# Class entries with branch hints on three engines, and a weight ring of nine units in place of seven

## The chip, the cores and the metric

The kernel runs on one core of a Trainium2 chip (trn2). The metric is the device time of one execution in microseconds, taken as the median of several runs. The engines are TensorE (PE, with its weight loads as PEld), VectorE (DVE), ScalarE (ACT), GpSimd (POOL) and SyncE (SP), which here issues most DMAs.

## The reference

Two decoder layers over 256 tokens of width 1024, all in float32. Each layer is a token mixer (attention heads of several kinds) and a feed-forward part, each wrapped in a modulated norm before and a gated norm after. The change lies in the last feed-forward part, a mixture of eight experts of which each token uses two, and in the last residual behind it:

```python
def swiglu(t, w_gate, w_up, w_down):
    return (jax.nn.silu(t @ w_gate) * (t @ w_up)) @ w_down

def moe(h, router_w, router_b, w_gate, w_up, w_down):
    ...
    logits = jnp.dot(t, router_w, preferred_element_type=F32) + router_b.astype(F32)
    top_val, top_idx = lax.top_k(logits, TOP_K)
    top_w = jax.nn.softmax(top_val, axis=-1)
    gates = jnp.sum(jax.nn.one_hot(top_idx, N_EXPERTS, dtype=F32) * top_w[..., None], axis=1)
    out = jnp.zeros_like(t)
    for e in range(N_EXPERTS):
        out = out + gates[:, e:e + 1].astype(t.dtype) * swiglu(t, w_gate[e], w_up[e], w_down[e])
    return out.reshape(b, s_len, d)
...
        x = x + gate[:, None, :] * rmsnorm(y, ffn_post_g[layer])
```

The gate and up weights of an expert are 1024 x 3584, the down weights 3584 x 1024: 44.0 MB for each expert, 352 MB for all.

## The kernel before

The kernel is written by hand for each engine, with semaphores. The mixers, the dense feed-forward part and the router come first and are not touched. What follows is the expert stage, which starts at about 676 us of the span and ends with the program.

**Classes.** Only an expert's own tokens are computed. The router counts them, and each expert gets one of six classes (`CLASSES`, line 60): one tile of up to 32 tokens ("quad", class 0), of up to 64 ("pair", class 1), of up to 128 ("full", class 2), or two tiles, full with quad (class 3), full with pair, full with full. A quad or pair tile multiplies raw float32 weights with its tokens as the stationary operand (lines 1117 and 1159). A full tile splits weights and tokens into a high and a low part (`w_hi` by ACT, line 1505; `w_lo` by DVE, line 1951) and makes three products of each (lines 1108 to 1110 and 1149 to 1151).

**The loop over the experts.** `expert_loop` (line 307) is run by PE, ACT and DVE, each with its own copy: at the head the engine loads the class of expert e, compares it with 0 to 4 and branches to that class's code. The six class bodies stand one behind another in the order of their numbers, class 0 right behind the head, and each holds the whole work on an expert. At its end it branches back to the head. A hint for this way back (`mark_branch_hint_location`, `branch_hint`) stands at the start of the body.

**The work of one expert.** 14 blocks of 256 hidden columns. PE makes gate and up of block 0 (`gate_up(0)`, line 1180), then for each block b gate and up of b + 1, the down product of b and the turn of b + 1. Before block 0, DVE adds the previous expert's scattered output to y (`add_scattered`, line 1938); PE waits for it ahead of the first turn. ACT makes `x_hi` (line 1535) and the first two `w_hi`, DVE the raw tokens `x_raw` (line 1988), `x_lo` (line 1984) and the first two `w_lo`. At the end ACT and DVE copy the down products (lines 1556 and 2013) and PE scatters them to the token rows (line 1202).

**The weights.** SP brings them in units of 1 MB, two DMAs each, in a fixed order: `UNIT_KINDS` (line 62) has 42 units for each expert, a and b (the two halves of gate and up of a block) and d (the down rows of a block): a0 b0 a1 b1 d0 a2 b2 d1 and so on, at the end a13 b13 d12 d13. Unit i goes to slot i mod 7 of a ring of seven (`MOE_RING`, line 56). Before it issues a unit, SP waits until PE has used the slot's last unit, the one seven units earlier (`moe_free`, line 522, then `moe_load`, line 527). SP works strictly in this order, across the border between experts: unit 6 of the next expert waits for d13, the last of the old one, and unit 7 of the next for its a0.

```python
        with sp.Fori(0, NE - 1) as e:
            for i in range(MOE_RING, MOE_UNITS + MOE_RING):
                moe_free(e, i)
                moe_load(e + i // MOE_UNITS, i % MOE_UNITS)
```

**x and the gate row.** `x_sb` (line 141) holds the residual. In the expert stage nobody touches it from the norm ahead of the router (line 1242 on ACT, 1593 on DVE) to the last residual. `gate_row` (line 147) gets its final value at line 1611 and is first used at line 2048, behind the last expert; `post_row` is not used after line 1611.

## Time and profile before

| | us |
|---|---|
| runs | 1776.87, 1782.36, 1790.5 |
| median | 1782.36 |
| profiled execution | 1790.5 |
| its span in the profile | 1788.7 |

The profile shows the execution of 1790.5 us: the span reaches from the first to the last instruction on the engines, and the 1.8 us beside it lie around it. Times in the views count from the span's start. An idle time is told with what ended it: another engine's instruction, a DMA, or "issue", where the engine waited for nothing that the profile shows. The mean granted clock of TensorE is 0.908 of full speed.

### The profile page before, as it was taken

To read this page: it belongs to the slowest core of one execution; us is meant where nothing else is said; L and a number is where in the kernel's file an instruction comes from. 1 tells how busy PE (TensorE), PEld (TensorE's weight loads), DVE (VectorE), ACT (ScalarE), POOL (GpSimd) and SP (SyncE) were. 2 spreads that over 40 slices of the span, in tenths; PEclk is the share of its full clock that TensorE was granted. 3 is DMA by queue.
4 is the path that set the end of the run, shared out by engine and by line. 5 is a ranking of instruction groups with operands and counts; after the bars stand their busy time and mean duration, and the time that the engine had idled before them with its cause. 6 is when DMAs were issued, how large, how long until landed. Compare 5 with 4: busy or idle time off the path is not lost.

```text
span 1788.7 us, 21913 instructions
## 1 busy us (share of the span) xinstructions
PE 1594.3 (89%) x7916; PEld 1001.4 (56%) x7917; DVE 676.8 (38%) x851; ACT 602.9 (34%) x860; POOL 178.4 (10%) x121
## 2 busy tenths in 40 slices
PE   4998999999996999887779999788999898899875
PEld 2753778887883674333236665334666443588432
DVE  0133456675104242010046564005665300688202
ACT  1103434433005322111145553115555211677211
POOL 0002039894002000000000000000000000000000
PEclk8988989999998599996789999768999999999877
DMA  9777077786546037999997676998776699999996
GB/s 351 260 238 259 1 260 250 265 266 195 185 156 221 24 118 243 374 372 373 376 313 255 234 248 233 375 374 300 236 255 229 213 371 374 344 356 355 346 374 239
DMA packets 349801, 483.42 MB, mean 270 GB/s; under 512 B 16565, under 2 KB 303879, under 8 KB 349703
## 3 DMA queue, kind: packets, MB, share of 16 engines
q1 hardware_dynamic: 330560, 433.51, 70.5%
q0 software_dynamic: 10368, 37.75, 6.0%
q10 hardware_dynamic: 8775, 10.77, 1.8%
q8 instruction: 71, 1.16, 0.3%
q14 instruction: 27, 0.22, 0.0%
HBM read 480.90 MB, written 4.22 MB: 271 GB/s over the span
## 4 chain that ended last, share of the span: by engine, by line
PE 62%; SPq 20%; DMA 6%; issue 4%; DVE 4%; ACT 3%; ACTq 1%; POOL 0%; DVEq 0%; PEldq 0%
SPq L542 13%; SPq L536 6%; PE ps L736 6%; PE ps L1117 5%; PE ps L727 5%; PE ps L1108 4%; PE ps L1110 4%; PE ps L1109 4%; PE ps L1159 3%; PE ps L1149 2%; PE ps L911 2%; DMA ring<-in_moe_w_up 2%; PE ps L913 2%; PE ps L912 2%; PE ps L1151 2%
## 5 line engine op out<-in xcount | busy, mean ns | idle before, releaser
L1117 PE MATMUL ps<-ring,ada_bg 128*32 128x512 f32 (+1 forms) x1344 | 242.2, 696 | 53.5 <-DMA ring<-in_moe_w_up 38.7
L1951 DVE TENSOR_TENSOR w_lo<-ring,w_hi 128x2048 fp32r<-128x2048 f32 x108 | 247.2, 2292 | 112.5 <-ACT w_hi L1505 112.4
L1505 ACT ACTIVATE w_hi<-ring 128x2048 fp32r<-128x2048 f32 x108 | 206.3, 1914 | 75.1 <-PE ps L1110 75.1
L1966 DVE TENSOR_TENSOR ada_bg<-ps,g_silu 128x64 f32<-128x64 f32 (+1 forms) x98 | 23.9, 244 | 503.2 <-ACT g_silu L1522 503.2
L1159 PE MATMUL ps<-ring,ada_bg 128*32 128x512 f32 (+1 forms) x672 | 122.9, 683 | 38.8 <-DMA ring<-in_moe_w_down 34.9
L1134 PEld LDWEIGHTS ps<-k_fold,ada_bg 128*128 128x128 f32 x784 | 110.0, 213 | 78.4 <-issue 54.9
L1513 ACT ACTIVATE ada_bg<-ps 128x512 f32<-128x512 f32 x98 | 57.8, 590 | 271.3 <-PE ps L1117 271.3
L1117 PEld LDWEIGHTS ps<-ring,ada_bg 128*32 128x32 f32 (+1 forms) x1344 | 51.4, 127 | 169.6 <-issue 88.2
L1108 PE MATMUL ps<-w_hi,x_hi 128*128 128x512 f32 x336 | 137.2, 408 | 7.9 <-DVE w_lo L1951 7.9
L1109 PE MATMUL ps<-w_hi,x_lo 128*128 128x512 f32 x336 | 132.9, 396 | 0.0
L1110 PE MATMUL ps<-w_lo,x_hi 128*128 128x512 f32 x336 | 132.7, 395 | 0.0
L1753 DVE TENSOR_TENSOR w_lo<-ring,w_hi 128x2048 fp32r<-128x2048 f32 x31 | 99.7, 3215 | 60.5 <-ACT w_hi L1350 60.5
L1134 PE MATMUL ps<-k_fold,ada_bg 128*128 128x32 f32 (+1 forms) x784 | 116.9, 296 | 3.5 <-ACT ada_bg L1513 3.5
L1522 ACT ACTIVATE g_silu<-ps 128x64 f32<-128x64 f32 (+1 forms) x98 | 23.4, 239 | 251.9 <-PE ps L1134 251.9
L1108 PEld LDWEIGHTS ps<-w_hi,x_hi 128*128 128x128 f32 x336 | 64.0, 191 | 46.0 <-issue 17.6
L1159 PEld LDWEIGHTS ps<-ring,ada_bg 128*32 128x32 f32 (+1 forms) x672 | 25.0, 123 | 114.4 <-issue 100.2
L727 PE MATMUL ps<-hT,ring 128*128 128x256 f32 x384 | 83.7, 380 | 0.8 <-DVE hT L1617 0.8
L1350 ACT ACTIVATE w_hi<-ring 128x2048 fp32r<-128x2048 f32 x31 | 59.6, 1924 | 67.5 <-PE ps L913 67.5
L604 POOL TENSOR_TENSOR ada_bg<-ada_bg,ada_w 128x1024 f32<-128x1024 f32 x21 | 79.4, 3782 | 1.6
L727 PEld LDWEIGHTS ps<-hT,ring 128*128 128x128 f32 x384 | 72.8, 190 | 11.6 <-DVE hT L1617 1.4
L1110 PEld LDWEIGHTS ps<-w_lo,x_hi 128*128 128x128 f32 x336 | 64.3, 191 | 14.2
L1109 PEld LDWEIGHTS ps<-w_hi,x_lo 128*128 128x128 f32 x336 | 64.4, 192 | 12.3
(314 smaller groups left out, 2393.9 us busy)
## 6 DMA issues: line engine op xcount, KB each, us to landing
ring<-in_moe_w_gate SPq DMA_DIRECT2D x192, 512.0 KB, 8.3
ring<-in_moe_w_up SPq DMA_DIRECT2D x192, 512.0 KB, 9.3
ring<-in_moe_w_down SPq DMA_DIRECT2D x192, 512.0 KB, 7.7
ada_w<-in_ada_w POOLq DMA_DIRECT2D x44, 512.0 KB, 4.4
ring_extra<-in_moe_w_gate SPq DMA_DIRECT2D x32, 512.0 KB, 5.7
ring_extra<-in_moe_w_up SPq DMA_DIRECT2D x32, 512.0 KB, 6.5
ring_extra<-in_moe_w_down SPq DMA_DIRECT2D x32, 512.0 KB, 8.2
ring<-in_ada_w SPq DMA_DIRECT2D x24, 512.0 KB, 8.2
```

Source lines behind the costliest of these rows:

```text
L536: sp.dma_start(r[:, k:k + 1, :], src[:, k:k + 1, :]).then_inc(s, 16)
L542: sp.dma_start(r[:, :, j * FB:(j + 1) * FB], src).then_inc(s, 16)
L727: last = mm(ps[:, bank, i * S:(i + 1) * S], w[:, k, i * P:(i + 1) * P], hT[:, k, :], start=(k == 0), stop=(k == KT - 1))
L736: last = mm(ps[:, bank, c * UCOL:(c + 1) * UCOL], lhs[:, k, c * P:(c + 1) * P], w[:, k, :], start=(k == 0), stop=(k == KT - 1))
L1108: mm(ps[:, c, :], xh, w_hi[t][:, q], start=(k == 0), stop=False)
L1109: mm(ps[:, c, :], xl, w_hi[t][:, q], start=False, stop=False)
L1110: last = mm(ps[:, c, :], xh, w_lo[t][:, q], start=False, stop=(k == KT - 1))
L1117: last = mm(ps[row:row + w, c, :], x_raw[:, k, 0:w], m_slot(units[t])[:, q], start=(k < tiles), stop=(k >= KT - tiles))
L1134: last = mm(ps[:, 2 + c, i * w:(i + 1) * w], gu_sb[:, i * P:(i + 1) * P], fold, start=True, stop=True)
L1159: last = mm(ps[row:row + w, 4 + 2 * c + n, :], h_raw[:, i * w:(i + 1) * w], m_slot(i0)[:, i * D + n * 512:i * D + (n + 1) * 512], start=(b ...
L1505: do(w_hi[t][:], m_slot(i)[:], ACT.Copy).then_inc(m_w_hi, 1)
L1951: v.tensor_tensor(w_lo[t][:], m_slot(i)[:], w_hi[t][:].bitcast(F32), ALU.subtract).then_inc(m_w_lo, 1)
```

## The change

The change has two parts.

**Entries.** The start of each class (PE's `gate_up(0)`, ACT's `x_hi` and first two `w_hi`, DVE's `x_raw`, `x_lo` and first two `w_lo`) is taken out of the class's body into an entry of its own. The six entries stand one behind another, right behind the head; the bodies, without these starts, follow behind all entries. The head branches to the entry, the entry to the body. A hint for the body stands at the start of the entry. The hint for the way back to the head moves from the start of the body to its last three blocks. It is done on PE, ACT and DVE alike.

**Ring.** Two slots are added: slot 7 lies in `x_sb`, slot 8 in the gate and post rows, which become one tensor. Units 7, 17, 27 and 36 of each expert use slot 7, units 8, 19 and 29 slot 8, and all others the seven old slots in turn. A unit's slot was mostly used nine units before; for units 2 to 6 of an expert it is still seven, and units 7 and 8 take slots that unit 36 and unit 29 of the old expert left. So that the space is free, SP stores x to DRAM after the last residual ahead of the stage and the final gate row once it is ready, then loads units 7 and 8 of the first expert. Behind the last unit it loads both back. DVE waits for them ahead of line 2048's product.

```diff
+MOE_SLOTS = 9
+SLOT_OF = {i: MOE_RING + j for j, uses in enumerate(((7, 17, 27, 36), (8, 19, 29))) for i in uses}
+for _i in range(MOE_UNITS):
+    SLOT_OF.setdefault(_i, (_i - sum(1 for _j in SLOT_OF if _j < _i and SLOT_OF[_j] >= MOE_RING)) % MOE_RING)
+SLOT_USERS = [[i for i in range(MOE_UNITS) if SLOT_OF[i] == slot] for slot in range(MOE_SLOTS)]
...
-    gate_row = sb("gate_row", [P, D])
-    post_row = sb("post_row", [P, D])
+    gate_post = sb("gate_post", [P, 2 * D])
+    gate_row, post_row = gate_post[:, 0:D], gate_post[:, D:2 * D]
...
+    m_ring += [x_sb[:].rearrange("p c d -> p (c d)"), gate_post]
 
     def m_slot(i):
-        return m_ring[i % MOE_RING]
+        return m_ring[SLOT_OF[i]]
...
-    def expert_loop(eng, who, body):
+    def expert_loop(eng, who, body, enter=None):
+        first = "enter" if enter else "class"
...
-            eng.br(f"{who}_class{len(CLASSES) - 1}")
+            eng.br(f"{who}_{first}{len(CLASSES) - 1}")
+            if enter:
+                for k, kinds in enumerate(CLASSES):
+                    with nc.body(f"{who}_enter{k}", parent=head, valid_engines=own):
+                        there = eng.mark_branch_hint_location()
+                        enter(kinds, e)
+                        eng.br(f"{who}_class{k}").branch_hint(there)
             for k, kinds in enumerate(CLASSES):
                 with nc.body(f"{who}_class{k}", parent=head, valid_engines=own):
-                    back = eng.mark_branch_hint_location()
-                    body(kinds, e)
+                    back = None if enter else eng.mark_branch_hint_location()
+                    back = body(kinds, e) or back
...
+            users = SLOT_USERS[SLOT_OF[i]]
+            kind, b = UNIT_KINDS[users[users.index(i) - 1]]
...
+        sp.wait_ge(x_new, 6)
+        sp.dma_start(x_dram, x_sb[:]).then_inc(x_in, 16)
+        sp.wait_ge(xn_act, 4)
+        sp.wait_ge(xn_dve, 4)
+        sp.wait_ge(x_in, 32)
+        moe_load(0, 7)
+        sp.wait_ge(gate_sb, 5)
+        sp.dma_start(gate_dram, gate_row[0:1, :]).then_inc(rows_in, 16)
+        sp.wait_ge(rows_in, 144)
+        moe_load(0, 8)
         with sp.Fori(0, NE - 1) as e:
-            for i in range(MOE_RING, MOE_UNITS + MOE_RING):
-                moe_free(e, i)
+            for i in range(MOE_SLOTS, MOE_UNITS + MOE_SLOTS):
+                moe_free(e, i % MOE_UNITS)
                 moe_load(e + i // MOE_UNITS, i % MOE_UNITS)
...
+        moe_free(NE - 1, SLOT_USERS[7][0])
+        sp.dma_start(x_sb[:], x_dram).then_inc(x_in, 16)
+        moe_free(NE - 1, SLOT_USERS[8][0])
+        sp.dma_start(gate_row, gate_dram.partition_broadcast(P)).then_inc(rows_in, 16)
...
-            gate_up(0, None)
+            if part == "enter":
+                gate_up(0, None)
+                return None
             pe.wait_ge(y_added, 2 * e + 2)
             turn(0)
             for b in range(MOE_NB):
+                if b == MOE_NB - 3:
+                    back = pe.mark_branch_hint_location()
...
+            if part == "enter":
+                act.wait_ge(side_done, e * SIDES + 4)
...
+                if full:
+                    hi("a", 0)
+                    hi("b", 0)
+                return None
...
+            if part == "enter":
+                dve.wait_ge(side_done, e * SIDES + 4)
...
+                if full:
+                    lo("a", 0)
+                    lo("b", 0)
+                return None
...
+        dve.wait_ge(rows_in, 160)
+        dve.wait_ge(x_in, 48)
         for c in range(2):
             last = v.tensor_tensor(xn[:, c, :], y_sb[:, c, :], gate_row[:], ALU.mult)
```

On DVE, this is the start of class 3 (full with quad) before; it stands behind the end of class 2, some 250 rows of the program behind the head. `ada_bg<-ada_w` is the copy that makes `x_raw`.

```order
L327 UNCONDITIONAL_BRANCH
L322 BRANCH_PREFETCH_HINT
L1979 ISA
L1988 COPY ada_bg<-ada_w 128x8x32
L1984 TENSOR_TENSOR x_lo<-ada_w,x_hi 128x8x128
L1950 ISA
L1951 TENSOR_TENSOR w_lo<-ring,w_hi 128x2048
L1950 REGISTER_ALU
L1951 TENSOR_TENSOR w_lo<-ring,w_hi 128x2048
L1936 ISA
L1938 TENSOR_TENSOR y_sb<-ps,y_sb 128x1024
```

In the kernel after, the same class's entry stands 17 rows behind the head and ends with a branch:

```order
L335 BRANCH_PREFETCH_HINT
L2026 ISA
L2035 COPY ada_bg<-ada_w 128x8x32
L2031 TENSOR_TENSOR x_lo<-ada_w,x_hi 128x8x128
L1996 ISA
L1997 TENSOR_TENSOR w_lo<-ring,w_hi 128x2048
L1996 REGISTER_ALU
L1997 TENSOR_TENSOR w_lo<-ring,w_hi 128x2048
L337 UNCONDITIONAL_BRANCH
```

The copy and the three subtractions moved to the entry; the additions to y (line 1938 before) are the first work of the body, which begins some 290 rows behind the head.

On SP, this is the end of the first loads of the expert stage before, units 4 to 6 of the first expert, and the first unit of the loop, unit 7:

```order
L536 DMA ring0<-in_moe_w_down 128x1024 x2
L542 DMA ring1<-in_moe_w_gate 128x4x256
L542 DMA ring1<-in_moe_w_up 128x4x256
L542 DMA ring2<-in_moe_w_gate 128x4x256
L542 DMA ring2<-in_moe_w_up 128x4x256
L550 UNCONDITIONAL_BRANCH
L550 ISA
L536 ISA
L536 DMA ring3<-in_moe_w_down 128x1024
```

After, from unit 6 on:

```order
L561 DMA ring2<-in_moe_w_gate 128x4x256
L561 DMA ring2<-in_moe_w_up 128x4x256
L571 DMA x_dram<-x_sb 128x2048
L555 DMA x_sb<-in_moe_w_down 128x1024 x2
L577 DMA gate_dram<-gate_post 1x1024
L561 DMA gate_post<-in_moe_w_gate 128x4x256
L561 DMA gate_post<-in_moe_w_up 128x4x256
L580 UNCONDITIONAL_BRANCH
L580 ISA
L561 ISA
L561 DMA ring3<-in_moe_w_gate 128x4x256
```

The two stores and units 7 and 8 moved ahead of the loop; the loop starts with unit 9, in the slot of unit 0.

## Rows read from the trace of the kernel before

**Rows 1.** Windows: length, engines' busy us, granted PE clock, DMA share, GB/s.
```profile
794.20:906.30 112.10, 84.84 (x483) 34.38 (x482) 8.10 (x24) 15.80 (x35) 0.00 (x0) 0.74 1.08 374
...
919.10:1100.90 181.80, 179.90 (x1001) 121.34 (x1002) 113.77 (x96) 98.63 (x103) 0.00 (x0) 0.99 0.72 245
```

**Rows 2.** Timeline at 906 us: start, us, engine, line, names, [idle before, releaser].
```profile
901.81 1.06 PE L1159 MATMUL ps<-ring,ada_bg 128*32 128x512 f32 x8 [0.99 <-DMA ring<-in_moe_w_down]
...
906.34 3.70 PE L1202 MATMUL ps<-hT,ada_bg 128*128 128x512 f32 x8 [0.81 <-DVE hT L2013]
...
912.49 1.28 ACT L1535 ACT_TABLE_LOAD   x1 [6.31 <-issue]
...
913.25 0.29 DVE L1988 COPY ada_bg<-ada_w 128x256 f32<-128x256 f32 x1 [6.97 <-issue]
...
919.12 0.47 PE L1108 MATMUL ps<-w_hi,x_hi 128*128 128x512 f32 x1 [1.36 <-DVE w_lo L1951]
```

**Rows 3.** Timeline at 1528 us, entry into the class of one full tile.
```profile
1527.85 3.70 PE L1202 MATMUL ps<-hT,ada_bg 128*128 128x512 f32 x8 [0.79 <-DVE hT L2013]
...
1528.80 1.28 ACT L1535 ACT_TABLE_LOAD   x1 [1.09 <-issue]
...
1535.42 0.76 PE L1108 MATMUL ps<-w_hi,x_hi 128*128 128x512 f32 x1 [3.86 <-DVE w_lo L1951]
```

**Rows 4.** Timeline at 1214 us, entry into the class full with quad.
```profile
1213.99 5.60 PE L1202 MATMUL ps<-hT,ada_bg 128*128 128x512 f32 x8 [0.82 <-DVE hT L2013]
...
1220.01 1.28 ACT L1535 ACT_TABLE_LOAD   x1 [6.16 <-issue]
...
1226.63 0.47 PE L1108 MATMUL ps<-w_hi,x_hi 128*128 128x512 f32 x1 [2.69 <-DVE w_lo L1951]
```

**Rows 5.** Timeline at 1101 us, from full with quad to quad.
```profile
1101.07 0.37 SPq L542 DMA_DIRECT2D ring<-in_moe_w_gate  x1
...
1102.87 0.29 DVE L1988 COPY ada_bg<-ada_w 128x256 f32<-128x256 f32 x1 [1.23 <-issue]
...
1108.53 1.92 PE L1117 MATMUL ps<-ring,ada_bg 128*32 128x512 f32 x16 [0.76 <-issue]
...
1109.81 0.88 SPq L536 DMA_DIRECT2D ring<-in_moe_w_down  x2
```

**Rows 6.** Timeline at 1408 us, from full with quad to pair.
```profile
1407.63 0.37 SPq L542 DMA_DIRECT2D ring<-in_moe_w_gate  x1
...
1418.49 5.35 PE L1117 MATMUL ps<-ring,ada_bg 128*64 128x512 f32 x16 [4.16 <-issue]
...
1421.67 0.88 SPq L536 DMA_DIRECT2D ring<-in_moe_w_down  x2
```

**Rows 7.** Timeline at 655 and 679 us, start of the expert stage.
```profile
655.25 1.15 ACT L1242 ACTIVATE xn<-x_sb,rs_r 128x1024 f32<-128x1024 f32 x1 [1.09 <-DVE rs_r L372]
...
661.78 1.23 DVE L1611 TENSOR_TENSOR gate_row<-gate_row,post_row 128x1024 f32<-128x1024 f32 x1
...
679.26 0.43 DVE L1988 COPY ada_bg<-ada_w 128x512 f32<-128x512 f32 x1 [1.01 <-ACT ada_w L1487]
...
681.08 5.35 PE L1117 MATMUL ps<-ring,ada_bg 128*64 128x512 f32 x16 [2.91 <-issue]
...
684.12 0.89 SPq L536 DMA_DIRECT2D ring<-in_moe_w_down  x2
```

**Rows 8.** Timeline at 1665 us, from full to quad.
```profile
1664.59 0.37 SPq L542 DMA_DIRECT2D ring<-in_moe_w_gate  x1
...
1669.97 0.83 SPq L536 DMA_DIRECT2D ring<-in_moe_w_down  x2
```

**Rows 9.** DMA issues: names, engine, count, KB each, median us to landing.
```profile
out<-x_sb SPq DMA_DIRECT2D x2, 512.0 KB, 2.7
```

**Rows 10.** Windows of 2 us at the end of the weight stream.
```profile
1768.00:1770.00 2.00, 0.86 (x8) 0.19 (x8) 0.00 (x0) 0.60 (x1) 0.00 (x0) 1.00 0.69 274
```

**Rows 11.** Timeline at 1779 us, first use of the gate row.
```profile
1779.29 2.36 DVE L2048 TENSOR_TENSOR xn<-y_sb,gate_row 128x1024 f32<-128x1024 f32 x2
```

More of the change, by code:

```diff
@@ L262, in build @@
     dense_s = FfnSems("dense")
-    m_landed = [sem(f"m_landed{i}") for i in range(MOE_RING)]
+    m_landed = [sem(f"m_landed{i}") for i in range(MOE_SLOTS)]
     m_gu_a, m_down, m_w_hi, m_w_lo, m_x_raw = (sem(f"m_{n}") for n in ("gu_a", "down", "w_hi", "w_lo", "x_raw"))
@@ L1082, in gather, with expert @@
             last.then_inc(side_ps, 1)
-        def expert(kinds, e):
+        def expert(kinds, e, part):
             order = [c for c in (1, 0) if c < len(kinds)]
@@ L1205, in expert @@
                         last.then_inc(scat_ps, 1)
+            return back
         pe.wait_ge(route_ready, 1)
@@ L1211, in _ @@
             gather(j, (0, 1, 4, 5)[j])
-        expert_loop(pe, "pe", expert)
+        expert_loop(pe, "pe", lambda kinds, e: expert(kinds, e, "rest"), lambda kinds, e: expert(kinds, e, "enter"))
     @block.scalar
@@ L1489, in gathered, with expert @@
             last.then_inc(side_done, 1)
-        def expert(kinds, e):
+        def expert(kinds, e, part):
             order = [c for c in (1, 0) if c < len(kinds)]
@@ L1530, in side @@
                     do(pick_gT[:, 0:n, :], ps[:, side_bank, 0:n * S].rearrange("p (s t) -> p s t", s=n), ACT.Copy).then_inc(side_done, 1)
[L1532 to L1540 removed]
+            if part == "enter":
+                act.wait_ge(side_done, e * SIDES + 4)
+                for c in (1, 0):
+                    if kinds[c:c + 1] == ("full",):
+                        do(x_hi[:, :, c * P:(c + 1) * P], x_next[:, :, c * P:(c + 1) * P], ACT.Copy).then_inc(m_x_hi[c], 1)
+                    else:
+                        act.sem_inc(m_x_hi[c], 1)
+                if full:
+                    hi("a", 0)
+                    hi("b", 0)
+                return None
             for b in range(MOE_NB):
+                if b == MOE_NB - 3:
+                    back = act.mark_branch_hint_location()
                 if full:
@@ L1561, in expert @@
                 act.sem_inc(m_act2[1], MOE_NB)
+            return back
         for j in (1, 3):
@@ L1565, in _ @@
             gathered(j, (0, 1, 4, 5)[j])
-        expert_loop(act, "act", expert)
+        expert_loop(act, "act", lambda kinds, e: expert(kinds, e, "rest"), lambda kinds, e: expert(kinds, e, "enter"))
         sqrt_table()
@@ L1882, in _ @@
         gate(3)
+        dve.sem_inc(gate_sb, 1)
         dve.wait_ge(xn_split, 1)
@@ L1939, in add_scattered, with expert @@
                             ALU.add).then_inc(y_added, 1)
-        def expert(kinds, e):
+        def expert(kinds, e, part):
             order = [c for c in (1, 0) if c < len(kinds)]
@@ L1995, in expert @@
             for b in range(MOE_NB):
+                if b == MOE_NB - 3:
+                    back = dve.mark_branch_hint_location()
                 if full:
@@ L2023, in expert @@
                 dve.sem_inc(m_h[1], MOE_NB)
+            return back
         picks(slice(1, 2))
@@ L2042, in _ @@
             gathered(j, (0, 1, 4, 5)[j])
-        expert_loop(dve, "dve", expert)
+        expert_loop(dve, "dve", lambda kinds, e: expert(kinds, e, "rest"), lambda kinds, e: expert(kinds, e, "enter"))
         for c in range(2):
```

43 lines of the change are left out of this document (16 added, 27 removed).

## Prediction

> **What bounds the kernel now.** I read the stretches of the expert stage first, one window for each expert, then the timeline at every change of expert, and last SP's DMA issues in the same places. The windows show two kinds of expert. A narrow expert, whose tokens fit 32 or 64 rows, runs at the rate of the weight stream: 374 GB/s and a DMA share of 1.08, while PE is busy for 84.84 of 112.10 us. A full expert is bound by PE, 179.90 busy of 181.80 us, with the stream at 245 GB/s [rows 1]. One unit is 1.0486 MB, so at 374 GB/s it takes 2.80 us, and the 42 units of one expert take 118 us. By the tile widths in the timeline the eight experts of this input are, in order: pair, quad, full with quad, quad, full with quad, pair, full, quad. So the stage alternates: stream, PE, stream, PE, stream, PE, stream. Time is gained only where PE stands still at the start of a PE part, or where the stream stands still at the start of a stream part.
>
> **Entries into full experts.** In the timeline at 906 us the last product of the old expert starts at 906.34, ACT's first instruction of the new one at 912.49 after 6.31 us in which it waited for nothing that the profile shows, and DVE's after 6.97. The first full product of PE starts at 919.12 and waited for w_lo [rows 2]. At 1528 us the same hand-over, into the class that holds one full tile, has no such gap: ACT starts 0.95 us after the last product's start (1527.85 to 1528.80) [rows 3]. From ACT's start to the first full product it is 6.63 us in the one and 6.62 in the other, and 6.62 at 1220 us [rows 2 to 4]. So the gap passes to PE one to one: 912.49 - 906.34 = 6.15 against 0.95, which is 5.20 us, and 1220.01 - 1213.99 = 6.02 against 0.95, which is 5.07 us. The only reason I see is that the code of this class lies far behind the head of the loop: the first classes in program order show none of it on ACT and DVE, the later one does, every time.
>
> The change puts the entry of each class right behind the head, with x_hi and the first two w_hi on ACT, x_lo and two w_lo on DVE, and the first gate and up products on PE; the hint for the rest of the class stands ahead of them. The entry work on ACT lasts to about w_hi's end, over 5 us by the 6.62 above, and so covers a fetch of 5.2 us. I take both gaps as gone: 10.27 us. What is late next is the weights: the first product of the second-last unit at 901.81 waited for its landing [rows 2], so the new expert's first two units land about 2 and 3 units later, at 907.4 and 910.2, and ACT would want them at 909.6 and 911.5. They are in time by some 1 to 2 us; if they were not, I would lose that much, so the lower bound is 3 us for each of the two.
>
> **Entries into narrow experts.** At 1418 us PE starts 4.16 us late, with only "issue" ahead of it; at 1108 us the same step took 0.76 [rows 5, 6]. That one goes into the second class, the other into the first, whose code follows the head. The difference, 3.4 us, should go. At the start of the stage x_raw is written by 679.26 + 0.43 = 679.69 and PE starts at 681.08 [rows 7], so at most 1.4, and I take 1.3 us. For the first class the change adds a branch, since its body now stands behind all entries. Its price is between 0 and the 4.16 us of [rows 6]; I take 0, because the two units that the entry frees and the two added ones keep the stream busy for 4 x 2.80 = 11 us in the meantime, and PE needs less time per unit than the stream in these experts. If that cover were gone, four stream parts would pay up to 4.16 each.
>
> **The ring.** Between a full and a narrow expert the stream stands still. At 1101.07 SP issues the last unit that has a free slot, and the next one only at 1109.81, when the new expert has used its first unit [rows 5]. That is 8.74 us for 2.80 us of work, so 5.9 us are lost; two more units, whose slots have been free for long, fill 5.6 of them. At 1407.63 and 1421.67 it is 14.0 us, 11.2 lost [rows 6]: the two units fill 5.6, and the 3.4 us of the paragraph above come off as well, as the first slot is free sooner; 9.0. At 1664.59 and 1669.97 it is 5.38 us, 2.6 lost, so no more than 2.6 can be filled [rows 8]. Ahead of the stage the stream stands still too: the next issue after the seven units is at 684.12 [rows 7]. The two extra units wait for x to be stored. x is read for the last time by ACT at 655.25 + 1.15 = 656.4, and the gate row is ready at 661.78 + 1.23 = 663.0 [rows 7]. A store of half a megabyte lands in 2.7 us [rows 9], so I estimate 657 to 660 for unit 7 to be issued and 666 for unit 8, both landed long ahead of 681: 5.6 us.
> The change gives nothing in the middle of a narrow expert, as the rate there is the stream's own, nor at 1528 us.
>
> **The end.** x and the gate row come back behind the last unit. The DMA share falls from 1.08 to 0.69 in 1768 to 1770 [rows 10], so the last unit lands near 1769.5; one megabyte more lands about 1772.3, half a megabyte about 1774, with some 2 us for the last answer 1776. They are needed at 1779.29 [rows 11]. So 3 us to spare; I count 0, and up to 3 us if that slack is used up by contention.
>
> **Sum.** Full entries 5.20 + 5.07; narrow entries 1.3 at the start and 3.4 (inside the 9.0); ring 5.6 at the start, 5.6, 5.6 (inside the 9.0), 2.6. Together 10.27 + 1.3 + 5.6 + 5.6 + 9.0 + 2.6 = 34.4 us. The profiled execution took 1790.5 us (span 1788.7) and would take 1756.1. It was the slowest of the three runs; their median is 1782.36, and I forecast 1748.0 for that.
>
> **Rivals.**
> 1. The entries pay and the ring doesn't: the extra units only move work of a stream that is saturated anyway, or SP's order holds them back, since unit 6 of the next expert still waits for the last unit of the old one, and units 7 and 8 stand behind it. Gain 10.27 + 3.4 + 1.3 = 15.0, time 1767. Against it: the 5.9 and 11.2 us of standstill come after that very unit [rows 5, 6].
> 2. The ring pays and the hints don't: the fetch of 5.2 us moves from the head to the border between entry and class. Gain 5.6 x 3 + 2.6 = 19.4, time 1763. Against it: the way back from the far end of a long class to the head has a hint in the kernel before, and costs DVE 1.23 us at 1102.87 [rows 5].
> 3. The slower one: each entry pays two fetches, one for the entry and one for the class, because neither hint arrives in time. Three full entries would pay six instead of two, four stream starts eight instead of parts of two (4.7 us), less 19.4 of the ring: 12 s - 24.1 for a fetch of s us, which at 5.2 is +38, time 1821. It is slower from s = 2.0 on. For it: PE's entries fill only 1.92 us at 1108 [rows 5], which no fetch fits into. Against it: the entries stand close behind the head, and a narrow entry's fetch falls into the stream's cover.
> The Trainium skill, Runtime: NRT & Kernel Launch, section Instruction fetch mechanics, speaks for rival 3: a taken branch whose target is outside the two blocks at hand has to fetch the target's block before it goes on. By that rule alone the way back to the head would stall too; the 1.23 us of [rows 5] says that it does not where there is a hint, so I give it little.
> 4. The change moves nothing that lasts, for instance because PE takes the earlier start back in clock: 1782.
> 5. More than forecast: after its standstills PE runs slower. The same eight products take 5.60 us at 1213.99 and 3.70 at 906.34 [rows 2, 4]; four entries with shorter standstills might give back up to 1.9 each: 7.6 more, time 1740.
>
> **How the numbers follow.** Forecast 0.60, rival 1 0.10, rival 2 0.14, rival 3 0.05, rival 4 0.04, rival 5 0.07. About 1%, 17.8 us, is what a measurement of this kernel can tell from no change. Faster: 0.60 + 0.07 and most of rival 2, whose 19.4 is just past the bound, and a little of rival 1: 0.81. Within 1%: the rest of rivals 1 and 2 and rival 4: 0.14. Slower: 0.05. The forecast's own gain lies between 27 (both full entries at 3 us, the end 3 us late) and 42 (rival 5 in full), which is 1740 to 1755. The range that leaves out no more than 2 in 10 reaches from 1732 to 1768: below, rival 5 and the spread of the runs; above, rivals 1 and 2.
>
> **What would show it.** Right: at the hand-overs into the wide class ACT's and DVE's "issue" waits fall to about 1 us and 6.6 us later PE runs full products; at the hand-overs out of it SP issues three units in a row, and the stream's gap is at most 3 us; in the narrow class PE may wait for code after its first products without a gap in the stream. Wrong: an "issue" wait of 4 us or more between entry and class ahead of work on the path, a standstill of the stream as long as now, or a last product of y and gate that waits for a DMA.

## The result and the profile after

Faster, by a third of what was forecast: 1776.61 us (20 runs, 1761.63 to 1785.64) against 1786.31 us of the kernel before beside it (20 runs), ratio 0.9936, interval 0.9916 to 0.9955: about 11.4 us in place of 34.4, and outside the range. In a second comparison (below, "the change again") the ratio was 0.9887, 0.9838 to 0.9935, or about 20 us.

The experts are numbered 1 to 8 here in the order in which they run: pair, quad, wide (full with quad), quad, wide, pair, full, quad. What the change moved is seen in three places. First the page of the profile after, among its costliest groups: line, engine, operation, names, count, busy us, mean ns, idle us before them and what ended most of it.

```profile
L1169 PE MATMUL ps<-k_fold,ada_bg 128*128 128x32 f32 (+1 forms) x784 | 118.6, 298 | 23.8 <-issue 23.1
```

L1169 is `turn(0)` and its successors, and a first turn is the first thing that PE does in a class body behind its entry. 23.1 us of waiting for nothing that the profile shows stand ahead of it. I call this the border wait. The profile also times the branch from the entry to the class (line 337) on PE's sequencer: count, and ns at least, in the median and at most. The second row is from the DMA view of 1100.2 to 1106.2 us, the branch of expert 4: a queue of kind "instruction", with packets, MB and share.

```profile
L337 PEldq COMPARE_BRANCH  x8: 184/6110/6532, 677.1 to 1655.5; - x8
...
q8 instruction: 2, 0.03, 3.0%
```

So PE stands in that branch, and code is moved while it does. The timeline at the third expert shows how it comes about (start, us, engine, line, names, [idle before, releaser]):

```profile
900.06 5.32 PE L1241 MATMUL ps<-hT,ada_bg 128*128 128x512 f32 x8 [0.81 <-DVE hT L2063]
...
901.06 1.28 ACT L1576 ACT_TABLE_LOAD   x1 [1.15 <-issue]
...
901.66 0.29 DVE L2035 COPY ada_bg<-ada_w 128x256 f32<-128x256 f32 x1 [1.65 <-issue]
...
907.68 0.47 PE L1143 MATMUL ps<-w_hi,x_hi 128*128 128x512 f32 x1 [0.45 <-DVE w_lo L1997]
...
916.72 1.67 PE L1169 MATMUL ps<-k_fold,ada_bg 128*128 128x32 f32 x8 [3.31 <-issue]
```

ACT's and DVE's gaps of 6.31 and 6.97 us [rows 2] are gone, and the first full product starts 7.62 us behind the scatter, 12.78 before. That is the 5.2 us of the forecast. But PE then stands for 3.31 us between the entry and the rest of the class, which starts at 916.72. At the fourth expert, out of the wide class into a quad [rows 5]:

```profile
1092.97 0.37 SPq L561 DMA_DIRECT2D ring<-in_moe_w_gate  x1
...
1094.08 0.96 SPq L555 DMA_DIRECT2D x_sb<-in_moe_w_down  x2
...
1095.23 0.38 SPq L561 DMA_DIRECT2D gate_post<-in_moe_w_gate  x1
...
1100.05 1.92 PE L1152 MATMUL ps<-ring,ada_bg 128*32 128x512 f32 x16 [0.37 <-issue]
...
1101.33 0.37 SPq L561 DMA_DIRECT2D ring<-in_moe_w_gate  x1
...
1102.44 2.72 SPq L555 DMA_DIRECT2D ring<-in_moe_w_down  x2
...
1106.50 1.91 PE L1169 MATMUL ps<-k_fold,ada_bg 128*128 128x32 f32 x8 [4.53 <-issue]
...
1110.48 0.38 SPq L561 DMA_DIRECT2D ring_extra<-in_moe_w_gate  x1
```

SP issues three units in a row, as foreseen. The next two follow at 1101.33 and 1102.44, when the entry has used the first two. Then nothing until 1110.48, as PE stands at the border and frees no slot. The windows (length, busy us of PE, PEld, DVE, ACT, POOL, granted clock, DMA share, GB/s) show what the stream makes of it:

```profile
1100.00:1104.00 4.00, 1.92 (x16) 0.43 (x16) 1.45 (x3) 1.88 (x2) 0.00 (x0) 1.00 1.07 368
1104.00:1108.00 4.00, 1.50 (x7) 1.50 (x8) 0.00 (x0) 0.00 (x0) 0.00 (x0) 0.59 1.04 362
1108.00:1112.00 4.00, 4.00 (x22) 1.20 (x26) 0.75 (x3) 0.30 (x2) 0.00 (x0) 0.55 0.39 133
```

The standstill that the ring filled comes back 8 us later. The border waits are 4.48, 3.31, 4.53, 3.31, 3.03 and 4.45 us at experts 2 to 6 and 8; the full expert, whose branch takes 0.18 us, has none. At the end x and the gate row are in time: the products of y and gate start 0.03 us behind the last addition (1765.38 + 1.23).

```profile
1765.38 1.23 DVE L1984 TENSOR_TENSOR y_sb<-ps,y_sb 128x1024 f32<-128x1024 f32 x1 [0.51 <-PE ps L1241]
...
1766.64 2.36 DVE L2101 TENSOR_TENSOR xn<-y_sb,gate_post 128x1024 f32<-128x1024 f32 x2
```

One reading aid for all that follows. PE's code ahead of the stage is the same in all kernels, yet the copy that writes x_raw started between 660.9 and 683.1 us in the 18 traces. So traces are compared by the stage alone, from the start of that copy to the first product of the last scatter: 1773.67 - 679.26 = 1094.4 us before, 1759.82 - 676.34 = 1083.5 us after. Two traces of one kernel differ by 3.3 to 3.7 us in it (three pairs).

### The profile page after: what moved, and what is told of

The parts are those of the page before. It is cut to its first block, busy times and chain, and to the rows that moved or that the text cites. A ratio compares the mean times of both kernels' runs of the same rounds, so it can differ in the third digit from the quotient of the medians.

```text
span 1776.0 us, 22016 instructions
## 1 busy us (share of the span) xinstructions
PE 1584.8 (89%) x7916; PEld 995.6 (56%) x7917; DVE 679.7 (38%) x851; ACT 603.7 (34%) x860; POOL 177.2 (10%) x121
## 4 chain that ended last, share of the span: by engine, by line
PE 64%; SPq 19%; issue 4%; DMA 4%; DVE 4%; ACT 3%; ACTq 2%; POOL 0%; DVEq 0%; PEldq 0%
SPq L561 13%; SPq L555 7%; PE ps L1152 6%; PE ps L771 6%; PE ps L762 5%; PE ps L1143 5%; PE ps L1145 4%; PE ps L1144 4%; PE ps L1194 3%; PE ps L1184 3%; PE ps L1169 2%; DMA ring<-in_moe_w_down 2%; PE ps L946 2%; PE ps L948 2%; PE ps L947 2%
## 5 line engine op out<-in xcount | busy, mean ns | idle before, releaser
L1997 DVE TENSOR_TENSOR w_lo<-ring,w_hi 128x2048 fp32r<-128x2048 f32 x90 | 205.7, 2291 | 86.7 <-ACT w_hi L1545 86.7
L1152 PE MATMUL ps<-ring,ada_bg 128*32 128x512 f32 (+1 forms) x1120 | 201.0, 690 | 33.8 <-DMA ring<-in_moe_w_up 31.1
L1545 ACT ACTIVATE w_hi<-ring 128x2048 fp32r<-128x2048 f32 x90 | 171.7, 1913 | 47.4 <-PE ps L1145 47.3
L1169 PEld LDWEIGHTS ps<-k_fold,ada_bg 128*128 128x128 f32 x784 | 111.3, 216 | 97.4 <-issue 78.6
L1143 PE MATMUL ps<-w_hi,x_hi 128*128 128x512 f32 x336 | 137.0, 408 | 4.4 <-DVE w_lo L1997 4.4
L1169 PE MATMUL ps<-k_fold,ada_bg 128*128 128x32 f32 (+1 forms) x784 | 118.6, 298 | 23.8 <-issue 23.1
L1798 DVE TENSOR_TENSOR w_lo<-ring,w_hi 128x2048 fp32r<-128x2048 f32 x31 | 102.5, 3307 | 60.6 <-ACT w_hi L1390 60.4
L1194 PE MATMUL ps<-ring,ada_bg 128*32 128x512 f32 (+1 forms) x560 | 103.5, 693 | 24.5 <-DMA ring<-in_moe_w_down 20.6
L1152 PEld LDWEIGHTS ps<-ring,ada_bg 128*32 128x32 f32 (+1 forms) x1120 | 43.4, 126 | 138.2 <-issue 75.3
L1390 ACT ACTIVATE w_hi<-ring 128x2048 fp32r<-128x2048 f32 x31 | 59.6, 1921 | 68.1 <-PE ps L948 68.1
L946 PE MATMUL ps<-w_hi,x_hi 128*128 128x512 f32 x176 | 70.4, 400 | 0.4 <-PE ps L718 0.4
```

What stands on the lines that cost most here:

```text
L1143: mm(ps[:, c, :], xh, w_hi[t][:, q], start=(k == 0), stop=False)
L1152: last = mm(ps[row:row + w, c, :], x_raw[:, k, 0:w], m_slot(units[t])[:, q], start=(k < tiles), stop=(k >= KT - tiles))
L1169: last = mm(ps[:, 2 + c, i * w:(i + 1) * w], gu_sb[:, i * P:(i + 1) * P], fold, start=True, stop=True)
L1194: last = mm(ps[row:row + w, 4 + 2 * c + n, :], h_raw[:, i * w:(i + 1) * w], m_slot(i0)[:, i * D + n * 512:i * D + (n + 1) * 512], start=(b ...
L1545: do(w_hi[t][:], m_slot(i)[:], ACT.Copy).then_inc(m_w_hi, 1)
L1997: v.tensor_tensor(w_lo[t][:], m_slot(i)[:], w_hi[t][:].bitcast(F32), ALU.subtract).then_inc(m_w_lo, 1)
```

## The experiments

Theory A: the ring pays what was forecast, and PE's split into entry and class gives a part of it back, as the rest of the class must be fetched while PE and the stream wait. Theory B: the two added units only move work of a saturated stream. Sixteen runs, all but one timed in five rounds. Ratios are against runs of the kernel before on the same chip; the stage is in us, each column from the first product of one expert's scatter to the next (experts 1 and 2 together, as one stream runs through both); where a row has two traces, the columns are their means.

| kernel | ratio (95%) | stage | 1+2 | 3 | 4 | 5 | 6 | 7 | 8 |
|---|---|---|---|---|---|---|---|---|---|
| before, two traces | 1 | 1094.4, 1097.9 | 227.1 | 194.4 | 113.1 | 193.9 | 121.5 | 137.4 | 108.8 |
| change, two traces | 0.9936 (.9916-.9955), 0.9887 (.9838-.9935) | 1083.5, 1079.8 | 223.8 | 191.8 | 112.8 | 193.6 | 114.3 | 137.4 | 108.2 |
| 1 ring only | 0.9894 (.9858-.9930) | 1077.0 | 223.4 | 194.0 | 109.6 | 190.8 | 112.3 | 137.4 | 109.4 |
| 2, 14 all entries, seven slots | 0.9915 (.9890-.9940), 0.9961 (.9934-.9988) | 1091.4, 1094.7 | 228.0 | 190.7 | 114.5 | 193.2 | 117.0 | 137.4 | 112.3 |
| 3 no entry hint | 0.9922 (.9891-.9952) | 1089.9 | 230.0 | 190.8 | 112.9 | 193.3 | 118.0 | 137.4 | 107.5 |
| 4 ring, ACT and DVE entries | 0.9856 (.9814-.9898) | 1077.1 | 222.3 | 190.9 | 110.6 | 193.5 | 112.8 | 136.7 | 110.3 |
| 5 ring, PE entries | 0.9926 (.9892-.9959) | 1088.5 | 223.8 | 194.4 | 113.1 | 194.5 | 115.8 | 137.5 | 109.5 |
| 6 PE entries reversed | 0.9931 (.9895-.9968) | 1090.8 | 222.9 | 187.5 | 117.2 | 193.0 | 118.8 | 136.6 | 114.6 |
| 7 PE entries long | 0.9866 (.9824-.9908) | 1080.8 | 223.7 | 196.4 | 110.3 | 196.5 | 110.2 | 136.6 | 107.1 |
| 9 long, no hint on PE | 0.9977 (.9944-1.0010) | 1087.3 | 230.6 | 193.9 | 110.0 | 195.5 | 113.0 | 137.4 | 106.8 |
| 10 long narrow, short wide | 0.9903 (.9870-.9935) | 1078.2 | 224.1 | 190.9 | 108.8 | 193.5 | 113.5 | 137.6 | 109.8 |
| 11 two entries swapped | 0.9900 (.9863-.9937) | 1082.8 | 223.7 | 189.1 | 114.8 | 193.1 | 116.7 | 137.4 | 107.9 |
| 12 as 10, placed otherwise | 0.9874 (.9827-.9921) | 1076.9 | 223.1 | 191.1 | 110.4 | 193.1 | 115.1 | 136.2 | 107.9 |
| 13 ACT and DVE entries, seven slots | 0.9958 (.9930-.9986) | 1094.3 | 227.6 | 189.5 | 115.2 | 192.7 | 121.1 | 137.4 | 110.8 |
| 16 as 4, long DVE entry | 0.9892 (.9857-.9927) | 1083.8 | 225.2 | 193.2 | 110.5 | 193.4 | 116.8 | 137.4 | 107.3 |

**1. The ring alone.** The change with the loop of before on all three engines.

```diff
-expert_loop(pe, "pe", lambda kinds, e: expert(kinds, e, "rest"), lambda kinds, e: expert(kinds, e, "enter"))
+expert_loop(pe, "pe", lambda kinds, e: expert(kinds, e, "enter") or expert(kinds, e, "whole"))
```

> The nine-unit ring with the loop of before on all three engines: each class one piece, the hint for the way back at its start. Theory A: the ring pays, and the split of PE's classes gives it back, by an issue wait of 3 to 4.5 us between entry and class. Then this is about 19 us below the kernel before (ratio 0.989), SP issues three units in a row at the hand-overs from a full to a narrow expert, the stream's gap there is at most 3 us, and PE has no issue wait ahead of the first turned products of a narrow expert. Theory B: the two units only move work of a saturated stream. Then the gain is at most 6 us, that of the start of the stage (ratio 0.997 or more).

19 us less by the ratio (0.0106 x 1793.4) and 19.2 by the stage (1077.0 against the mean of 1096.2): theory B falls. Timeline at the fourth expert and the stream's window:

```profile
1096.75 1.92 PE L1152 MATMUL ps<-ring,ada_bg 128*32 128x512 f32 x16
...
1099.39 1.08 PE L1169 MATMUL ps<-k_fold,ada_bg 128*128 128x32 f32 x8 [0.72 <-ACT ada_bg L1553]
...
1101.66 0.38 SPq L561 DMA_DIRECT2D ring_extra<-in_moe_w_gate  x1
```
```profile
1104.00:1108.00 4.00, 4.00 (x36) 1.85 (x35) 0.23 (x1) 0.87 (x3) 0.00 (x0) 1.00 1.05 388
```

From the entry's products to the first turn it is 2.64 us here and 6.45 in the change, and the stream has no gap.

**2 and 14. All entries, seven slots.** The change without the ring (`m_slot(i)` is `m_ring[i % 7]` again, and units 7 and 8, the stores and the reloads are out).

> Entries and hints as in the change, with the ring of seven. Theory A: ACT's and DVE's gaps of 5 us at the two full entries go, but PE waits 3 to 4.5 us between entry and class in seven of eight experts; with two units less in flight each of the narrow ones passes it on to the stream. Between 5 us below and 8 us above the kernel before (ratio 0.997 to 1.005). Theory B: the entries are what the change's 11 us come from, so 8 us or more below the kernel before (ratio at most 0.9955).

The first time 0.9915, which is theory B's side, with a stage only 3 us shorter; so it was run again:

> All entries with the ring of seven once more. By its times it was 15 us below the kernel before, by its trace 3 us from the start of the stage to the last scatter (1091.4 against 1094.4). If the times were right, 0.989 to 0.994 comes again and the stage takes about 1080 to 1084 us; if the trace was right, the ratio is 0.996 to 1.000 and the stage takes 1089 to 1093.

0.9961 and 1094.7 us, a little above the range expected if the trace was right: all entries together are worth about 3 us of stage, no more than two traces of one kernel differ by. The border wait is shorter here, though:

```profile
1101.60 1.92 PE L1124 MATMUL ps<-ring,ada_bg 128*32 128x512 f32 x16 [0.37 <-issue]
...
1105.55 1.07 PE L1141 MATMUL ps<-k_fold,ada_bg 128*128 128x32 f32 x8 [2.02 <-issue]
```
```profile
1101.00:1105.00 4.00, 2.16 (x17) 0.43 (x16) 1.74 (x3) 1.39 (x2) 0.00 (x0) 1.00 0.23 73
```

3.95 us from entry to first turn where the DMA share is 0.23, 6.45 where it is 1.04 to 1.07. The change shows the same within one trace: its branch takes 3.59 us at expert 1 (DMA share 0.16 from 676 to 681 us) and 6.07 to 6.53 at experts 2 to 6 and 8 (share 0.99 to 1.08). One border goes against it: at expert 2, where the stream runs with seven slots as well, this kernel waits 4.48 us in its first trace and 2.23 in its second, with a share of 1.05 to 1.07 in both.

**3. No hint from entry to class.** `eng.br(f"{who}_class{k}")` without `.branch_hint(there)`.

> The change without the hint on the branch from an entry to its class; all else as it is. If the hint at the head of an entry brings the code, PE's waits between entry and class grow from 3.0 to 4.5 us to about 5 to 6.5 us and ACT and DVE get waits of 3 us or more there: 10 to 25 us above the changed kernel. If on PE it does nothing (theory A in its strong form, the fetch starts with the branch), PE's waits stay at 3.0 to 4.5 us and the time is within 4 us of the changed kernel's 1776.6.

By the ratio, 0.9922, it lies where the change does; by the stage it is 6 to 10 us longer. PE's wait is the same without the hint; ACT's is not (2.33 us in the change at that place):

```profile
1406.96 1.28 ACT L1553 ACT_TABLE_LOAD   x1 [7.34 <-issue]
...
1664.30 1.91 PE L1169 MATMUL ps<-k_fold,ada_bg 128*128 128x32 f32 x8 [4.55 <-issue]
```

**4. PE's loop as before, the rest of the change kept.** The line of experiment 1 for PE alone.

> The change with PE's loop as before (one piece for each class, the hint for the way back at its start); ACT's and DVE's entries and the ring stay. Theory A: 10.3 (ACT and DVE at the two full entries) + 19.4 (ring) + 1.3, without the 3.4 of the one narrow entry: about 27 to 31 us below the kernel before, ratio 0.983 to 0.985, and 16 to 20 us below the changed kernel. If PE's split is not what gives the gain back, it is within 4 us of the changed kernel's 1776.6, ratio about 0.994.

26 us by the ratio, just short of the 27 to 31 expected, and 19.1 by the stage; the ring alone has 19.2. So by the stage ACT's and DVE's entries add nothing to it. Timeline at the third expert:

```profile
907.32 3.04 PE L1152 MATMUL ps<-ring,ada_bg 128*32 128x512 f32 x16 [4.27 <-issue]
...
910.29 0.80 PE L1143 MATMUL ps<-w_hi,x_hi 128*128 128x512 f32 x1
```

PE's own fetch of this class ran beside ACT's and DVE's before (its branch at the head takes 6.05 us from 907.96 there, 6.09 from 900.97 here) and comes out now: 4.27 us, and the first full product starts 10.94 us behind the scatter (899.35), not 7.6.

**5. PE's entries alone, with the ring.**

> The ring and PE's entries as in the change; ACT and DVE with the loop of before. Theory A (PE's split gives the ring's gain back): PE waits 3 to 4.5 us at the border in every expert, on top of ACT's and DVE's late start at the full ones, so of the 0.9894 of the ring alone little is left: ratio 0.995 to 1.002. If PE's split costs nothing that lasts, the ratio stays near 0.989.

0.9926, between the two expectations; by the stage 11.5 us above the ring alone. The border wait at expert 4 is 4.55 us.

**6. PE's six entries in reverse order.** `reversed` in the loop that writes them, on PE.

> The change with PE's six entries in reverse order, so that the entry of the first class stands right ahead of that class's body. Theory A1 (the border wait is the fetch of a block that is not the next one in the program): the waits of the narrow quad experts, 4.48, 4.53 and 4.45 us in the change, fall under 1.5 us, those of the class with one full tile and of the pair class stay at 3 us or more; 7 to 12 us below the change, ratio about 0.987 to 0.990. Theory A2 (any branch at that place costs it, wherever the target is): all waits stay and the ratio is that of the change, about 0.994.

Half of A1: the quad experts' border waits went, but at expert 4 5.55 us came ahead of the entry, now the farthest from the head, and at expert 8 2.20 us ahead of it and 3.77 inside it; the ratio stayed the change's, 0.9931. Against expectation the wide class lost its border wait, and expert 3 took 187.5 us.

```profile
913.62 1.01 PE L1169 MATMUL ps<-k_fold,ada_bg 128*128 128x32 f32 x8
...
1100.56 4.98 PE L1152 MATMUL ps<-ring,ada_bg 128*32 128x512 f32 x16 [5.55 <-issue]
```

**7 and 9. Long entries on PE, with and without the hint.** The entry also holds the first turn and block 0:

```diff
             if part == "enter":
                 gate_up(0, None)
-                return None
-            pe.wait_ge(y_added, 2 * e + 2)
-            turn(0)
-            for b in range(MOE_NB):
+                pe.wait_ge(y_added, 2 * e + 2)
+                turn(0)
+            for b in range(1) if part == "enter" else range(1, MOE_NB):
```

> The change with a longer entry on PE: the first turned products, the second gate and up block, the first down block and the side step of block 0 also stand in the entry, so hint and branch are 15 to 25 us apart in place of 2 to 11. If the hint works on PE and was only too late, the border waits fall under 1 us everywhere, and the ratio is about 0.985 to 0.988. If the hint does nothing on PE, waits of 2 to 4.5 us stand ahead of the second down block in every expert and the ratio is 0.991 to 0.996, as with the change. An issue wait at the head of the third class's entry or later would show how far the code behind the head is at hand.

> The long entries of PE without PE's hint on the branch from entry to class; ACT and DVE keep theirs. If the hint is what took the border waits away in the long version, waits of 3 to 5 us come back on PE ahead of the third gate and up block of every narrow expert and of the two wide ones, and the time is 6 to 15 us above that version (ratio about 0.990 to 0.995). If the hint does nothing on PE and only the distance matters (code that lies close behind is brought in anyway), the waits stay away and the ratio is about 0.987.

With the hint the borders of the narrow experts are free: at expert 4 the third gate and up block follows the turn without a wait. The price is at the wide experts, whose entry is cut by a wait of 4.93 us in the middle of its first products. Without the hint 5.05 us stand ahead of the same block; the ratio of 0.9977 is above the range expected for it, and at the wide experts no border wait came back.

```profile
1094.29 1.08 PE L1169 MATMUL ps<-k_fold,ada_bg 128*128 128x32 f32 x8
1095.30 1.93 PE L1152 MATMUL ps<-ring,ada_bg 128*32 128x512 f32 x16
```
```profile
897.22 3.63 PE L1152 MATMUL ps<-ring,ada_bg 128*32 128x512 f32 x11 [4.93 <-issue]
```
```profile
1101.55 1.08 PE L1171 MATMUL ps<-k_fold,ada_bg 128*128 128x32 f32 x8
...
1107.68 1.94 PE L1154 MATMUL ps<-ring,ada_bg 128*32 128x512 f32 x8 [5.05 <-issue]
```

The branch itself, first with the hint, then without:

```profile
L337 PEldq COMPARE_BRANCH  x8: 306/410/1483, 671.2 to 1644.5; - x8
...
L337 PEldq COMPARE_BRANCH  x8: 312/6070/7327, 674.0 to 1654.1; - x8
```

So PE's hint works here. In the short entries of the change it has little time at the narrow experts: between hint and branch there are 0.3 us at experts 4 and 6 (1099.85 and 1100.18 at expert 4) and 1.9 to 2.0 at 2 and 8, against 8.3 or more in experiment 7. Time is not all, though: at the wide experts the change's hint stands 7.9 us ahead of its branch (902.01 and 909.95, 1208.17 and 1216.11), and the branch still takes 6.51 and 6.53 us.

**8. The change again.**

> The changed kernel itself, beside the other three on one chip: ratio 0.9936 within its interval (0.9916 to 0.9955), border waits of 3.0 to 4.5 us on PE as before.

0.9887, a little below the interval of the first comparison and overlapping it; border waits of 3.07 to 4.88 us.

**10 to 12. Where the code lies.** 10: long entries for the classes without a full tile, short ones for the others. 11: the change with two of PE's entries swapped. 12: 10 with class 3's entry third and class 2's body first.

```diff
-for k, kinds in enumerate(CLASSES):
+for k in (0, 1, 2, 4, 3, 5) if who == "pe" else range(len(CLASSES)):
+    kinds = CLASSES[k]
     with nc.body(f"{who}_enter{k}", parent=head, valid_engines=own):
```

> The change with the long entry on PE for the two narrow classes alone; the classes with a full tile keep the short one. From the long version the narrow experts keep 110 us each (the change: 112 to 115); from the reversed one, whose third class was entered and left without a wait, the wide experts are 188 to 191 us each (the long version: 196.5). 10 to 14 us below the long version, ratio 0.978 to 0.982. Rival: the wide class's border wait of 3.3 us comes back, as in the change; then 6 to 8 us below the long version, ratio 0.982 to 0.985.

> The change with PE's entries of classes 3 and 4 swapped, so that the entry of class 3 stands 88 instructions further from the head, as far as in the reversed order, and all else as it is. If what decides is whether the entry crosses the end of a piece of code that is fetched in one go (stalls in three versions end at the same place in the built program, 401 to 403 instructions behind the head's last branch, and at 1024 more), class 3's border wait of 3.3 us falls under 1 us at both wide experts and the quad experts keep 4.5: 3 to 7 us below the change, ratio 0.987 to 0.992. If not, all waits stay and the ratio is the change's.

> The version before (long entries on PE for the narrow classes, short ones for those with a full tile) with the code placed otherwise: PE's entry of class 3 right behind those of the two narrow classes, and the body of class 2 ahead of that of class 0. Theory P (what is left of border waits, 4.86 us at one quad expert, 2.05 at a pair and 2.40 at a wide one, comes from where entry and body lie against the pieces in which code is fetched): no wait of 2 us or more is left on PE's borders, the narrow experts behind a wide one take 107 to 110 us, the wide ones 188 to 191; 6 to 12 us below the version before, ratio 0.980 to 0.986. Theory T (the hint only needs time, and how much the fetch takes varies with the weights in flight, wherever the code lies): waits of 2 to 5 us stay at some borders, ratio 0.987 to 0.992.

11 did what was expected of the waits, though its stage of 1082.8 us is no shorter than the change's: at the wide experts the first turn follows without an issue wait, the quads keep theirs.

```profile
913.03 1.01 PE L1170 MATMUL ps<-k_fold,ada_bg 128*128 128x32 f32 x8
...
1103.30 1.91 PE L1170 MATMUL ps<-k_fold,ada_bg 128*128 128x32 f32 x8 [5.15 <-issue]
```

10 went worse than its rival by the ratio, and 12 as theory T: the border of expert 4 waits 4.86 and 5.17 us although its entry is the long one of experiment 7, which had no wait there, while experts 2 and 8 have none.

```profile
1116.96 2.79 PE L1154 MATMUL ps<-ring,ada_bg 128*32 128x512 f32 x12 [5.17 <-issue]
```

The records of the branches tell 7 from 10 and 12. At expert 4 hint and branch are 10.2 us apart in 7 (1084.08 and 1094.24), but 6.5 in 10 and 12 (1091.93 and 1098.43, 1104.16 and 1110.66). What took the time is the branch before, PE's way back to the head: 0.91 us in 7, 5.29 in 10 and 4.66 in 12, seen as little idle time because the old expert's scatter products still run. At expert 3 in 10 and 12 the branch into the entry takes 4.53 and 4.58 us, the hint is 3.5 and 3.6 us ahead of its branch, and the border waits 2.40 and 2.44.

**13, 15 and 16. Sizes.** 13: entries of ACT and DVE alone, seven slots. 15: the kernel before. 16: as 4, with the two additions to y_sb and the gates moved into DVE's entry.

> The entries of ACT and DVE alone: the ring of seven and PE's loop of before. Forecast of this term: 10.3 us below the kernel before, ratio 0.994. If PE's own fetch, which stood behind ACT's and DVE's before, takes the place of a part of it (2.2 and 4.3 us ahead of PE's first product at the two wide entries with the nine-unit ring), it is 4 to 7 us, ratio 0.996 to 0.998. From the start of the stage (x_raw written) to the last scatter the profile then shows 1084 to 1091 us against 1094 of the kernel before.

> The kernel before once more, for a second trace: from x_raw written to the last scatter 1094.4 us in the first. Within 3 us of that, if the differences between the traces of the other kernels are more than what one kernel shows from execution to execution (3.6 us between the two of the change).

> The ring with the entries of ACT and DVE and PE's loop of before, and on DVE the entry also holds the two additions to y_sb and the gates, so that its border comes some 7 us later. If DVE's border wait of 3.3 us at the second wide expert is a hint that comes too late, it falls under 1 us there, and the time is 1 to 3 us below the version with the short entry (ratio 0.983 to 0.986). If it stays, it stands ahead of w_lo of the second block, and the ratio is 0.986 to 0.989.

13 measures the first term: ratio 0.9958 (7.5 us, interval 2.5 to 12.5), stage 1094.3, 1.9 us below the mean of before, above the range expected for it. The two wide experts are 6.1 us shorter (388.3 to 382.2), and the other experts together 4.3 longer. 15 gave 1097.9, 3.5 us from the first trace where at most 3 were expected, so stage differences below about 4 us say nothing here. 16 moved DVE's border wait and didn't remove it: 3.33 us ahead of y_sb in experiment 4, now

```profile
1219.69 2.29 DVE L1997 TENSOR_TENSOR w_lo<-ring_extra,w_hi 128x2048 fp32r<-128x2048 f32 x1 [4.18 <-issue]
```

## Why the prediction was wrong

**Full entries, 10.27 forecast, 2.9 found (experts 3 and 5: 388.3 to 385.4).** The gap went and the first product came 5.16 and 5.01 us earlier. The step that failed is "What is late next is the weights". They were in time; late was PE's own fetch, which before ran beside ACT's and DVE's: 3.31 us at the border, or 4.27 ahead of the entry where PE has none (experiment 4). Experiments 6 and 11, without this border wait, have 187.5 and 189.1 us at expert 3, 6.9 and 5.3 less than before: there the term is whole. At expert 5 no version with entries got more than 1.2; with 11 as with the change a wait of over 3 us stands there on DVE.

**Narrow entries.** At the start PE follows x_raw at once (676.34 to 676.90, 0.56 us, in place of 1.82 [rows 7]): the 1.3 of the forecast. At expert 6 PE's 4.16 us [rows 6] fell to 0.55 and 3.03 came back behind the entry.

**The price of the extra branch on PE, taken as 0.** This is the step that cost most beside the first. The upper bound was nearly right (4.16 for each; 3.03 to 4.53 us of border wait was found), the choice was not. It rested on a cover of 11 us, four units counted from the entry. But the two added units are issued at 1094.08 and 1095.23, 5 to 6 us ahead of the entry, and a part of that time is over when PE gets there. Five units from 1092.97 on are 14 us of stream at 2.80, until about 1107; the next unit came at 1110.48. At expert 4 the change has 0.3 us of the 5.6, the ring alone 3.5; at expert 8 0.6 of 2.6. At expert 2 the cover held, as the stream runs there anyway: experts 1 and 2 together are 223.8 us with the change and 223.4 with the ring alone.

**The ring, 19.4 forecast, 19.2 found** (experiment 1), though not place by place: 3.7 of 5.6 at the start, 3.5 of 5.6 at expert 4, 9.2 of 5.6 at expert 6, none of 2.6 at expert 8, and 3.1 at expert 5 that I did not foresee. So the mechanism is shown (three units in a row, no gap in the stream), but that the totals agree is in part luck. The end cost nothing, as forecast.

**The sum.** In the stage, ring 19.2, ACT's and DVE's entries 0 to 2 on top, PE's entries -2.7 to -6.4 (change against experiment 4) where the forecast had +4.7: 13 to 18.5, against 14.5 measured by the mean of two traces each. That the border waits are there is shown; what they cost in all is not, as 2.7 to 6.4 is hardly more than two traces of one kernel differ by, and the change's second ratio (0.9887) can't be told from those of the ring alone (0.9894) and of experiment 4 (0.9856). Rival 2 had named the mechanism (the fetch moves from the head to the border between entry and class) and given it 0.14, but it let the ring pay in full; that the border wait would use up a part of what the ring adds was in none of the rivals.

The Trainium skill, Runtime: NRT & Kernel Launch, section Instruction fetch mechanics, says that each engine's sequencer fetches the next piece of code through a DMA queue of its own, and that a taken branch to code outside the pieces at hand waits for that fetch. The runs agree: packets of a queue of kind "instruction" land inside PE's branch at expert 4, and without a hint 3.09 to 5.45 us stand at every narrow border of experiment 9. I had weighed this rule against a row on a hint that worked, the way back to the head on DVE [rows 5]. PE's own way back, in the same trace, says otherwise:

```profile
L325 PEldq COMPARE_BRANCH  x8: 85/258/5310, 790.7 to 1773.8; - x8
```

Behind the two wide experts it took 5.31 and 5.12 us (from 1101.80 and 1408.36), with the hint given some 187 us earlier; the scatter products that still ran hid all but the 0.76 us of [rows 5] at the first. The change has 4.99 and 5.05 us there, experiments 1 and 4 0.65 to 0.77. In the change the hint of expert 4's entry comes only when this way back is over. Whether a short way back would have saved the border wait there was not tried.

The same section of the Trainium skill gives 256 instructions, 16 KiB, for a piece of code; the two packets above are of 16 KB each. Counted in the built programs, the waits in mid-code of experiments 3, 6 and 7 lie (within 2) 402 and 402 + 1024 instructions behind the head's last branch. In the change the entry of class 3 (126 to 213 behind it) lies across 402 - 256 = 146; in 6 and 11 (195 to 282, 214 to 301) it lies across none. This fits the border waits of expert 3 in these three. It is an argument from three layouts and not shown: the entries of 10 and 12 lie across none either and wait 2.4 us there, which their late hint may explain, but in 12 the branch at expert 5 takes 6.43 us with the hint 7.8 us ahead.

**What stays open:** why PE's way back from a wide expert takes 5 us in some kernels and under 1 in others; why 7.9 us between hint and branch were too few at the wide experts of the change; whether the other experts are longer where the wide ones are shortened with seven slots (4.3 us in experiment 13, hardly more than two traces of one kernel differ by), and why; why DVE's hint leaves a wait of 3.3 to 4.2 us at expert 5. That wait is a fetch too by its place: in the change a packet of code (queue q14) starts at 1217.23, inside the 3.35 us ahead of y_sb that end at 1219.25, and one at 1217.68 inside the 4.18 us of experiment 16. Experiments 1, 4, 10 and 12 have stages of 1077 to 1078 us, 2 to 7 below the change; they can't be told from each other. By the ratio experiment 4 (0.9856) is the fastest, 26 us below the kernel before, with an interval below that of the change's first comparison and overlapping that of its second. It needs nothing but the change with PE's loop left as it was.

## What to carry to other kernels

A hint covers a fetch only if the time between hint and branch is longer than the fetch, on that engine and under the load of that moment: at PE's narrow experts 6.5 us were too few while weights flow, and 8.3 were enough. Even then it may not: 7.9 us were too few at the change's wide experts, and 187 for the way back behind them. So read how a hint did on the engine in question, and not on another. When a wait goes, look for the same kind of wait on the other engines behind it before looking at the next resource; and count a cover from the moment its work is issued, not from the moment it is needed. Two edits that each fill the same silence are not worth their sum: what filled the stream's gap here kept the DMA engines busy in the moment in which PE's code had to come.

## What the runs showed that was not expected

- The branch to code that has to be fetched mostly takes longer on PE while weights flow: in the change 3.59 us at a DMA share of 0.16 and 6.07 to 6.53 at 0.99 to 1.08; from the entry's first product to the first turn 3.95 us at a share of 0.23 (experiment 2), and 6.08 to 6.48 at 1.00 and more (six quad borders of the change and of experiment 3, with and without the hint).
- A hint 0.3 to 2.0 us ahead of its branch changed nothing on PE (4.15 to 4.55 us of border wait at the quads without, 4.45 to 4.88 with); 10.2 us ahead, it removed 5.05 us.
- PE's branch back to the head, which no idle time of the page points to, takes 5 us behind the wide experts in the kernel before and in the change.
- The same code ahead of the stage took 660.9 to 683.1 us in 18 executions, more than the whole effect under study; and six runs of one kernel gave 0.9915 once where twelve gave 0.9961 later, intervals that barely overlap.
